# A hybrid S5 and convolution decoder: gated unit in two parts, norms by Ln and Exp, tables ahead of the turned y, the second half's x fetched early

**Trace summary.** One profiled execution on the slowest core, in us unless ns is written; L12 is line 12 of the kernel. 1 busy time (PEld: TensorE's weight loads), 2 busy tenths in 40 slices (PEclk: granted clock), 3 DMA queues, 4 the chain that ended last, 5 costly groups with the idle time before them and its releaser, 6 DMA issues.

```text
span 4572.8 us, 65781 instructions; the slowest of 8 cores (4542.6 to 4572.8 us)
## 1 busy us (share of the span) xinstructions
PE 3823.8 (84%) x22952; PEld 1811.2 (40%) x22952; DVE 2100.9 (46%) x3989; ACT 1309.1 (29%) x1968; POOL 804.9 (18%) x1033
## 2 busy tenths in 40 slices
PE   2546999878998689996899578998899879997897
PEld 1322444434444334443344233444344434443343
DVE  4644573535736366453622437224531644134612
ACT  3324231342313433133311233113420342124310
POOL 3521062210532105411000020002000210002000
PEclk9778999989999899998999789999999989998999
DMA  4374355742557425575244662457344743466243
GB/s 98 90 171 90 67 110 126 169 93 49 112 127 167 101 47 117 133 151 119 47 74 96 157 148 47 83 110 167 75 76 93 160 102 66 100 115 149 48 86 75
DMA packets 239519, 481.35 MB, mean 105 GB/s; under 512 B 130464, under 2 KB 146464, under 8 KB 213536
## 3 DMA queue, kind: packets, MB, share of 16 engines
q0 software_dynamic: 37008, 247.55, 31.5%
q1 hardware_dynamic: 202192, 229.60, 18.5%
HBM read 645.79 MB, written 82.61 MB: 159 GB/s over the span
## 4 chain that ended last, share of the span: by engine, by line
PE 55%; DVE 17%; DMA 12%; issue 5%; ACT 5%; SPq 4%; POOL 1%; DVEq 0%; ACTq 0%; POOLq 0%
PE ps L298 51%; DVE arena L836 4%; DVE xn L844 3%; DMA arena<-scrS 3%; DVE arena L840 2%; DVE tmpf L857 2%; SPq L1465 2%; DMA arena<-scrC 2%; DMA scrY<-arena 2%; DMA arena<-scv 2%; DVE arena L844 2%; PE ps L282 1%; SPq L1398 1%; DMA scrUd<-u 1%; PE ps L455 1%
## 5 line engine op out<-in xcount | busy, mean ns | idle before, releaser
L298 PE MATMUL ps<-xn,wsl 128*128 128x512 bf16 (+1 forms) x11520 | 2156.1, 345 | 163.6 <-DVE xn L844 85.2
L298 PEld LDWEIGHTS ps<-xn,wsl 128*128 128x128 bf16 x11520 | 984.3, 99 | 1302.3 <-issue 281.1
L298 PE MATMUL ps<-arena,wsl 128*128 128x512 bf16 (+1 forms) x4160 | 755.1, 339 | 30.8 <-DVE arena L836 30.1
L1235 POOL DMA_DIRECT2D wsl<-wall x256 | 140.0, 547 | 2913.5 <-PE ps L298 2837.1
L1222 POOL TENSOR_TENSOR arena<-arena 128x512 bf16<-128x512 f32 (+4 forms) x428 | 479.8, 1131 | 674.2 <-DVE arena L937 317.5
L836 DVE TENSOR_TENSOR arena<-tmpf,ps 128x512 bf16<-128x512 f32 (+1 forms) x440 | 247.8, 582 | 731.8 <-PE ps L298 636.7
L298 PEld LDWEIGHTS ps<-arena,wsl 128*128 128x128 bf16 x4160 | 351.1, 98 | 434.2 <-issue 47.6
L793 ACT ACTIVATE tmpf<-ps 128x512 f32<-128x512 f32 (+1 forms) x440 | 225.3, 514 | 930.1 <-PE ps L298 842.9
L836 DVE TENSOR_TENSOR x<-x,ps 128x512 f32<-128x512 f32 x320 | 176.6, 582 | 537.6 <-PE ps L298 537.4
L572 ACT ACTIVATE arena<-x 128x4096 bf16<-128x4096 f32 (+1 forms) x45 | 132.9, 2953 | 930.4 <-DVE x L836 904.4
L298 PE MATMUL ps<-u,wsl 128*128 128x512 bf16 (+1 forms) x1280 | 277.2, 371 | 72.7 <-DVE arena L836 38.2
(11 more groups left out here) (150 smaller groups left out, 3001.2 us busy)
## 6 DMA issues: line engine op xcount, KB each, us to landing
wsl<-wall POOLq DMA_DIRECT2D x192, 1024.0 KB, 8.8
arena<-scrS SPq DMA_DIRECT2D x128, 578.0 KB, 9.0
wsl<-wall POOLq DMA_DIRECT2D x64, 704.0 KB, 7.4
arena<-scrC SPq DMA_DIRECT2D x128, 264.0 KB, 14.3
scrC<-cext SPq DMA_DIRECT2D x8, 1716.0 KB, 14.4
x<-xp SPq DMA_DIRECT2D x4, 2048.0 KB, 15.2
scrU<-u SPq DMA_DIRECT2D x64, 128.0 KB, 2.2
arena<-scrU SPq DMA_DIRECT2D x64, 128.0 KB, 5.8
```

The lines of the kernel that those rows point to most:

```text
L298: m = pe.matmul(ps[:, b, :n], lhsT=wv[:, kt, c:c + 128], rhs=src[:, kt, t0:t0 + n], start=kt == 0, stop=kt == kt_n - 1)
L1235: pool.dma_start(out=wsl[i % 3][:, 0:n], in_=D["wall"][l, s, :, 0:n]).then_inc(*dma(f"w_in{i % 3}", i))
```

**Timings so far.**

| what | value |
|---|---|
| median of three runs | 4581.18 us |
| time of the profiled execution | 4574.39 us |
| its span on the slowest core | 4572.8 us |
| PE busy | 3823.8 us (84%) |
| PE weight load busy | 1811.2 us (40%) |
| DVE busy | 2100.9 us (46%) |
| ACT busy | 1309.1 us (29%) |
| POOL busy | 804.9 us (18%) |
| mean granted TensorE clock | 0.924 |
| span of the eight cores | 4542.6 to 4572.8 us |

**Reference program.**

```python
def hybrid_layer(x, h_re, h_im, cbuf, p):
    xn = rmsnorm(x, g_mix)
    z = xn @ w_in
    u, cv, cg = ...                       # 512 channels each
    gates = jax.nn.sigmoid(z[..., D_SSM + 2 * D_CONV:])      # 2048 channels
    y, hr, hi = s5_layer(u, h_re, h_im, ...)
    yg = jax.nn.gelu(y) @ w_glu
    ya = yg[..., :D_MODEL] * jax.nn.sigmoid(yg[..., D_MODEL:])
    c = cv * jax.nn.sigmoid(cg)
    c, new_buf = causal_dwconv(c, cbuf, conv_w, conv_b)      # 31 taps
    c = jax.nn.silu(layernorm(c, ln_g, ln_b))
    yb = c @ w_pw
    merged = gates[..., :D_MODEL] * ya + gates[..., D_MODEL:] * yb
    x = x + merged @ w_out
    hn = rmsnorm(x, g_ffn) @ w_ff_in
    x = x + (jax.nn.silu(hn[..., :D_FF]) * hn[..., D_FF:]) @ w_ff_out
    return x, hr, hi, new_buf
```

**Patch.** Five parts. (1) GLU units 0 to 3 are done before the convolution, unit 4 before the layer norm's sums of the first tile, and units 5 to 7 between and after the other sums; the ring's slot order and the engines' programs follow. (2) Each norm takes the inverse root as Exp(-0.5 Ln(v + eps)) on ScalarE in place of Sqrt and a reciprocal; Square is done for seven blocks and then for the eighth; the products wait for each normed block by itself. (3) S5 steps are placed one later in places, and the queue issues the store and the load of the turned y one and two steps later, behind the fetches of the tables. (4) The powers Pre, Pim, PimS and PreN of the table building have two buffers. (5) The second half's x is fetched after the output product of the first half's last layer into buffers of its own, and its first norm is done under that FFN; the final norm of the first half writes to three places, and its tiles 1 and 2 are done within the second half's first pass.

```diff
-          ("gate", 2, 8, 512), ("gate", 3, 8, 512), ("cw", 0, 1, 4096), ("glu", 0, 4, 1024), ("glu", 1, 4, 1024),
+          ("gate", 2, 8, 512), ("gate", 3, 8, 512), ("glu", 0, 4, 1024), ("cw", 0, 1, 4096), ("glu", 1, 4, 1024),
-S5_AT = {("cvcg", 3): [0, 1], ("gate", 0): [2, 3], ("gate", 1): [4], ("gate", 2): [5, 6], ("gate", 3): [7],
-         ("gate", 4): [8, 9], ("gate", 5): [10], ("gate", 6): [11, 12], ("gate", 7): [13], ("gate", 8): [14, 15],
-         ("gate", 9): [16, 17]}
+S5_AT = {("cvcg", 3): [0], ("gate", 0): [1], ("gate", 1): [2, 3], ("gate", 2): [4, 5], ("gate", 3): [6],
+         ("gate", 4): [7, 8], ("gate", 5): [9], ("gate", 6): [10, 11], ("gate", 7): [12], ("gate", 8): [13, 14],
+         ("gate", 9): [15], ("gate", 10): [16, 17]}
...
             def column(event, freed, key, wv, c, src, t0, n, norm=None):
                 for kt in range(kt_n):
+                    if norm is not None:
+                        pe.wait_ge(*(val("dve_xn", *norm) if kt == 7 else val("dve_xn", *norm, kt)))
                     m = pe.matmul(...)
...
# TensorE, behind the gates
+                    pe.wait_ge(*val("uq_in", h, l, 3))
+                    if h == 0:
+                        pe.wait_ge(*val("uqd_in", l))
+                    for nt in range(4):
+                        glu_unit(nt)
                     (the convolution)
+                    glu_unit(4)
                     lnstat(h, l, 0)
-                    pe.wait_ge(*val("uq_in", h, l, 3))
-                    if h == 0:
-                        pe.wait_ge(*val("uqd_in", l))
-                    for nt in range(8):
-                        (GLU unit nt)
-                        if nt == 1:
-                            lnstat(h, l, 1)
-                        if nt == 3 and h == 0:
-                            lnstat(h, l, 2)
+                    glu_unit(5)
+                    lnstat(h, l, 1)
+                    glu_unit(6)
+                    if h == 0:
+                        lnstat(h, l, 2)
+                    glu_unit(7)
...
                     for g in range(5):
                         ffout_part(g, range(NT))
+                        if hl == (0, L - 1) and g in (1, 3):
+                            stats(("mix", 1, 0), g // 2, 512)
...
# ScalarE
-                act.activation(out=sqb[:, :, :n], in_=x[:, :, t0:t0 + n], func=AF.Square).then_inc(*up("act_sq", tag, ti))
+                act.activation(out=sqb[:, 0:7, :n], in_=x[:, 0:7, t0:t0 + n], func=AF.Square).then_inc(*up("act_sq7", tag, ti))
+                act.wait_ge(*val(*x_ready))
+                act.activation(out=sqb[:, 7, :n], in_=x[:, 7, t0:t0 + n], func=AF.Square).then_inc(*up("act_sq", tag, ti))
...
-                act.activation(out=tmpf[t][:, :n], in_=ps[:, b, :n], func=AF.Sqrt, bias=epsc[:, 0:1]).then_inc(*up("act_sqrt", tag, ti))
+                own(act.activation(out=tmpf[t][:, :n], in_=ps[:, b, :n], func=AF.Ln, bias=epsc[:, 0:1]))
+                act.activation(out=tmpf[t][:, :n], in_=tmpf[t][:, :n], func=AF.Exp, scale=-0.5).then_inc(*up("act_sqrt", tag, ti))
...
# VectorE
             def xnorm(tag, t0, n, ti, g, out):
-                own(dve.reciprocal(out=tmpf[t][:, :n], in_=tmpf[t][:, :n]))
                 for kt in range(8):
-                    i = STT(out(kt), x[:, kt, t0:t0 + n], g(kt), tmpf[t][:, :n], ALU.mult, ALU.mult)
-                i.then_inc(*up("dve_xn", tag, ti))
+                    key = (tag, ti) if kt == 7 else (tag, ti, kt)
+                    STT(out(kt), x[:, kt, t0:t0 + n], g(kt), tmpf[t][:, :n], ALU.mult, ALU.mult).then_inc(*up("dve_xn", *key))
...
-                        own(dve.reciprocal(out=lnv[:, :n], in_=lnv[:, :n]))
...
# the SP queue
                     table_in(h, l, step + 4)
-                if step in GELU_AT:
-                    y_bounce(h, l, GELU_AT[step])
+                if step - 1 in GELU_AT:
+                    y_store(h, l, GELU_AT[step - 1])
+                if step - 2 in GELU_AT:
+                    y_load(h, l, GELU_AT[step - 2])
...
+                    if (h, l) == (0, L - 1):
+                        sp.wait_ge(*val("pe_out", h, l, 7, NT - 1))
+                        sp.dma_start(out=xo1, in_=D["xp"][:, :, 1024:1536]).then_inc(*dma("x_pre0", 0))
+                        sp.dma_start(out=xin1[0], in_=D["xp"][:, 0:6, 1536:2048]).then_inc(*dma("x_pre1", 0))
+                        sp.dma_start(out=xin1[1], in_=D["xp"][:, 6:8, 1536:2048]).then_inc(*dma("x_pre1", 0))
```

More of the change, by code:

```diff
@@ L205, in build, with xin @@
         actb = carve(0, [22, NTM], BF16)
[L207 to L217, removed]
+        t1b = carve(R2, [768], F32)
+        t2b = carve(R2 + 3072, [612], F32)
+        tbb = carve(R2 + 5520, [4, 153], F32)
+        magL = carve(R2 + 7968, [32, NE], F32)
+        p1 = carve(R2 + 11040, [1024], F32)
+        p2 = carve(R2 + 15136, [1024], F32)
+        pin = [carve(R2 + 19232 + 1024 * i, [4, 4, 16], F32) for i in range(2)]
+        cP, sP = (carve(R2 + 21280 + 384 * i, [4, NE], F32) for i in range(2))
+        Pre, Pim, PimS, PreN = ([carve(R2 + 22048 + 384 * (2 * j + i), [4, NE], F32) for i in range(2)] for j in range(4))
+        Bs, Bsw, bb1, bb2 = (carve(R2 + 25120 + 256 * i, [4, 16], F32) for i in range(4))
+        assert R2 + 26144 <= R3
+        actf = carve(0, [22, NTM // 2], F32)
+        xo1 = carve_ya(0, [8, 512], F32)
+        xin1 = [cext[:].rearrange("p c r n -> p (c r n)")[:, 0:6144].bitcast(F32).rearrange("p (k n) -> p k n", n=512),
+                u[:].rearrange("p k n -> p (k n)")[:, 0:2048].bitcast(F32).rearrange("p (k n) -> p k n", n=512)]
+        def xin(ti, kt):
+            return xo1[:, kt, :] if ti == 0 else xin1[kt // 6][:, kt % 6, :]
+        halves = lambda a: a.rearrange("p (a b) -> p a b", a=2)
         stage = [carve_ya(0, [2, REC], F32), cext[:].rearrange("p c r n -> p (c r n)")[:, 0:4624].bitcast(F32).rearrange(
@@ L291, in used, with column @@
                 C.at[("w_used", load_of[(h, l, name, g)])] = event
-            def column(event, freed, key, wv, c, src, t0, n):
+            def column(event, freed, key, wv, c, src, t0, n, norm=None):
                 b = bank(freed, *key)
@@ L392, in u_part @@
                             for ti in tis:
-                                column("pe_u", "act_u", hl + (nt, ti), wv, 128 * nt, xn, *T[ti])
+                                column("pe_u", "act_u", hl + (nt, ti), wv, 128 * nt, xn, *T[ti],
+                                       norm=(("mix", h, l), ti) if nt == 0 else None)
                         used(h, l, "u", 0, "pe_u", h, l, 3, NT - 1)
@@ L545, in pe_prog @@
                     ffout_part(7, T1)
-                for ti in T1:
-                    stats(("fin", h), ti, T[ti][1])
+            stats(("fin", 1), 1, 512)
         def act_prog(act):
@@ L552, in act_prog, with own @@
             prev_sq = [None]
+            nstep = [0]
+            def own(i):
+                nstep[0] += 1
+                i.then_inc(*up("act_own", nstep[0]))
+                act.wait_ge(*val("act_own", nstep[0]))
             def tmp(key, freed_by):
@@ L650, in act_prog @@
                     first(1)
-                    if l == 0:
-                        norm(("mix", h, l), *T[0], 0, ("x_in", h, 0))
+                    if (h, l) == (0, 0):
+                        norm(("mix", h, l), *T[0], 0, ("x_in0", h))
                     def u_part(tis):
@@ L703, in act_prog @@
                     elif h > 0 and l == 0:
-                        act.wait_ge(*val("y_out", 0, 2))
+                        for ti in range(3):
+                            act.wait_ge(*val(f"y_out{ti}", 0))
                     for i in range(16):
@@ L737, in ln_root @@
                         act.wait_ge(*val("dve_lnv", h, l, ti))
-                        act.activation(out=lnv[:, :n], in_=lnv[:, :n], func=AF.Sqrt, bias=epsc[:, 0:1]).then_inc(*up("act_lns", h, l, ti))
+                        own(act.activation(out=lnv[:, :n], in_=lnv[:, :n], func=AF.Ln, bias=epsc[:, 0:1]))
+                        act.activation(out=lnv[:, :n], in_=lnv[:, :n], func=AF.Exp, scale=-0.5).then_inc(*up("act_lns", h, l, ti))
                     def ln_out(ti, cts):
@@ L825, in act_prog @@
                         prep_b(l + 1, NQ - 1)
+                    if (h, l) == (0, L - 1):
+                        for ti in range(2):
+                            norm(("mix", 1, 0), *T[ti], ti, (f"x_pre{ti}", 0))
                     if l + 1 < L:
@@ L829, in act_prog @@
                         norm(("fin", h), *T[0], 0, ("dve_ffo", h, l, 7, 0))
-                for ti in T1:
-                    norm(("fin", h), *T[ti], ti, ("dve_ffo", h, L - 1, 7, ti))
+            norm(("fin", 1), 512, 512, 1, ("dve_ffo", 1, L - 1, 7, 1))
         def dve_prog(dve):
@@ L856, in xnorm, with xnorm_in, final @@
                 dve.wait_ge(*val("act_sqrt", tag, ti))
-                own(dve.reciprocal(out=tmpf[t][:, :n], in_=tmpf[t][:, :n]))
                 for kt in range(8):
```

(52 more changed lines are left out.)

174 lines of the change are left out of this document (99 added, 75 removed).

**Outcome.** The edit saved 5.5% of the run time.

The kernel after took 4365.57 us, the median of four runs (4320.5 to 4676.8), beside 4738.89 us for the kernel before in four runs (4567.91 to 4914.6). The ratio is 0.9453, with a 95% interval of 0.9384 to 0.9522. That is 5.5%, or 251 us of 4581.18. The forecast of 4370 us meant a ratio of 0.954 and a gain of 4.6%: the direction is right, but the forecast ratio lies outside the interval, on the small side. That 4370 lies so close to the median of 4365.57 is chance; the two fastest executions took 4320.5 and 4328.16 us.

A forecast was written before the change was run, and what follows sets the result against it. The prediction took the kernel as a TensorE stream, busy 84% of the span, where only gaps can be won. Gains of 110, 45, 30 and 40 less 15 made 210 us, for 4370 us, between 4300 and 4460.

The forecast's parts named there:

- a TensorE stream with gaps: Whole kernel: TensorE is busy for 84% of the span; the change can win gaps, not work, with equally many matmuls.
- the 210 us of the sum: Whole kernel: forecast gain, 110 + 45 + 30 + 40 - 15 = 210 us.
- The convolution's wait of 128.6 us: Depthwise convolution's wait for shifted rows, eight layer passes: four GLU units ahead of it take away 110 of 128.6 us.
- 15 were charged for the layer norm and for y turned a gate later: Layer norm has four instead of eight GLU units to hide under, y turned one gate later: 15 us lost over the passes.
- For the RMSNorms 45 us: TensorE's waits for normed x: 45 of 85.2 us go, with the reciprocal replaced and a start on the first normed tile.
- The tables fetched ahead of y: TensorE's waits for S5 tables: 30 of 84.5 us go, as tables are fetched ahead of the turned y.
- Between the halves 40 us: Stores of y and norms between the halves: TensorE no longer waits 40 us, the second half's norm being done under the FFN.
- The way in which the time could have ended on the other side: Turned y comes after the gates, wait moves to the GLU, layer norm exposed some 20 us in each of eight passes: 4650 us.

**Why the prediction was near, and where its steps missed.**

The main cause of the gain is that four of eight GLU units now stand between the gates and the convolution, in place of its wait for shifted rows from DRAM. With the GLU order alone put back, the kernel took 0.9679 of the time before instead of 0.9453, some 104 us of the 251; the convolution then waited 179.7 us on core 5, against 78.2 in the kernel after. Between two kernels that both have the old places of the S5 steps and the old queue order the same split is worth 118 us on core 5. The second cause is the norms: with Sqrt, reciprocal and coarse waits put back alone, core 5 took 80 us more, and the eight cores 91 on average. Of the 251 us, a part shows up as a higher clock and not as a shorter wait.

- The prediction took the kernel for a TensorE stream with gaps, in which gaps and not work can be won, and its sum counted gaps only. This is the step that failed, and it made the forecast too small. TensorE's idle time on core 5 fell by 176 us, less than the 210 us of the sum; the other 67 us are the same 22952 matmuls in 3749.1 instead of 3816.4 us, with the mean granted clock up from 0.93 to 0.95. The two levels are 1.2 and 2.4 GHz, and TensorE worked for 389 us at the lower one before and for 264 after, which makes 63 of the 67 us. For the norms it is shown that the closed waits raised the clock: with them put back core 5 lost 79.9 us, of which 28.4 are busy time (3777.6 against 3749.1), and on three other cores 21 to 29 us were busy time. For the GLU order it is less sure: put back alone it cost 95.9 us on core 5, of which 15.9 are busy time (3765.0), but on core 7 105.9 us with 0.6 of busy time. How much clock a closed wait gives back can't be said in one figure. Four single gaps put into a full stream, the FFN's second product, cost 70.0 us for 63.4 of idle time; 32 short gaps in the FFN's first product left the clock at 0.99 with 49.8 us of idle time in 210.4, and with 77.4 in 268.2 raised the busy time by 35 us. What tells these apart stays open.
- The convolution's wait of 128.6 us was to shrink by 110, because the GLU units ahead of it need only the turned y (y sent through DRAM to change its layout), which was to arrive first; 15 were charged for the layer norm and for y turned a gate later: 95 us. The GLU order is worth 96 us on core 5 and 104 us by the ratio, so the net is right by luck and its parts are not. The wait did not go: 78.2 of 127.7 us stayed on core 5, and 25.9 us of new waits for the turned y stand before it. Part of the worth is another one: the split saves ScalarE 36 table loads of 1.28 us, and TensorE waits 11.5 instead of 28.6 us for the GLU's sigmoids. And the layer norm was not exposed by the split; with the norms put back its stretch grew by 36.0 us on core 5, 30 on average over the cores, where the sum had charged a loss.
- For the RMSNorms 45 us were expected. Putting the norms back cost 44 us outside the layer norm's stretch on core 5 (27.9 at the end of the output product, 14.0 in the FFN's second product, 8.7 in the first pass, less 6.6 in the FFN's first product), which looks right, but 61 us on average over the eight cores, so this term was too small as well. The waits for normed x fell from 89.9 to 4.9 us. The exchange is not free for ScalarE: with Sqrt put back it is busy for 1271.3 us on core 5, with Ln and Exp for 1310.4. That the kernel before had 1309.8 comes from the table loads that the GLU order saves. The Exp has no table load of its own: there are 35 loads ahead of the RMSNorms' root with Ln and Exp and 35 with Sqrt put back, at 1.28 us each. The Trainium skill, page "ScalarE: Activation LUTs", section "Table sets: the hidden batching unit", states that Ln and Exp share a set so that one load serves both. The trace agrees: no load stands between them. The Trainium skill, page "ScalarE: Activation LUTs", section "What ACT_TABLE_LOAD costs", puts the load alone at about 1283 ns and a switch at about 2.66 us together with a drain. The trace agrees on the load, at 1.28 us each; it has no row for the drain.
- The tables fetched ahead of y were to bring 30 us. They bring nothing: with the places of the S5 steps and the queue order put back, core 5 took 4309.7 us against 4318.2. The 49 us less of waits for tables are paid with 51 us more of waits for y and for the convolution's rows. One queue issues all three, and y is turned one gate later; the places and the queue order were put back together, so which of them delays y more stays open. The waits for tables did go, more of them than forecast; what was missed is that the reordering delays something else that is on the path too.
- Between the halves 40 us were expected. The last FFN product of the first half lost 50 us (135.3 to 85.6), but the pass that follows took 162.7 us to its gates' end instead of 135.8, so 23 us are left. This part was not undone alone; with the norms put back the FFN product keeps its 85.6 us, so its 50 us are not the norms'. The SP queue shows where the rest went. This is the chain of the kernel after there, on core 5 (start us, us, what):

```profile
2397.09 6.36 SPq L1598
...
2403.55 21.40 SPq L1594
...
2425.05 19.09 SPq L1522
...
2444.22 0.38 SPq L1522
...
2445.19 1.94 DMA scrU<-u
```

L1598 is the fetch of x, L1594 the small store of the samples' y and L1522 the store of u that the S5 steps wait for. The 2 MB transfers that used to be awaited one by one, a store of y and two fetches of x, are now sent together, and u's store of 128 KB is issued only behind them. The fetches of x stand here a second time: the early fetch fills the buffers for the norm, and the residual is still read at L1598. With the fetches at L1598 moved behind those of u, the pass took 147.3 us to its gates' end instead of 162.7 (that run also had gaps in a later stretch). That is 15.4 of the 26.9 us; what the stores of y cost there was not measured. The Trainium skill, page "DMA: Bandwidth & Descriptors", section "Queues, rings and completion order", states that each DMA engine takes the descriptors of one ring in ring order. No run here shows the order inside a DMA engine; what the trace shows is that the issue of u's store took 19.09 us behind the large transfers.

- The way in which the time could have ended on the other side was that the turned y comes late, so that the wait moves from the convolution to the GLU, and that the layer norm stands exposed. The wait did move in part, 25.9 us on core 5 and 61.4 on the slowest core, but the 20 us per pass for the layer norm, which would have made it a loss, did not come.

On core 5 the GLU order with tables and y (109.5 us together), the norms (79.9) and the passage between the halves (23.0) make 212 of 243.5 us. Some 31 us are left. They stand in the stretch from the norm to the gates' end, which took 820.5 us before and still 789.6 with the GLU order, tables and y undone; core 5 shows none of the norms' worth there, the eight cores 17 us on average. Averaged over the cores the same three are 109, 91 and 22 of 248 us, and 26 are left. The second buffer for the powers and the interplay of the parts are candidates; neither was tried alone, and this stays open.

**What to carry to other kernels.**

Work whose data are there early is the filler for a wait on data that come late, and it should be taken from what already waits behind; how long the wait then is matters less than that it lies under something. Reordering the transfers of one queue is a trade: before counting the wait that it shortens, ask which transfer now goes last and what needs that one. And a closed wait can also give back clock, here 21 to 29 us of busy time in the 77 to 106 us that the norms were worth on four cores, so that a sum of waits alone forecasts too little. Last, a core's figures are one sample: what the norms were worth in one kind of stretch was 1 us on core 5 and 30 on core 7.

**What the runs showed of the hardware that was not expected.**

- A single gap of 5 to 33 us in TensorE's stream cost 1.10 times its length, though the granted clock of those stretches fell to between 0.98 and 0.83: the half clock lay mostly over the gap.
- Thirty-two gaps with 49.8 us of idle time left the clock of the stretch at 0.99; in the same places with 77.4 us it fell to 0.88, and the busy time of the same matmuls rose from 155.4 to 190.8 us.
- The issue of a 128 KB store took 19.09 us of the SP queue's time when transfers of 2 MB had been issued shortly ahead of it, against 0.38 us for the next one; the samples' small store of y ahead of it took 21.40 us.
- Moving the GLU's sigmoids away from the layer norm's functions saved 36 table loads on ScalarE, 243 to 207 at 1.28 us each; Ln and Exp in place of Sqrt added none.
